# Modulation by scales ahead of the keys' weights, shifts by a bias row

## The diff under test

The units come in the order 4, 5, 6, 7 (scales), then the weights of head 0, then 0, 1, 2, 3 (shifts). `uTp` is multiplied by the scale alone. The first four groups of head 0 are computed before the shifts are there and stay in PSUM banks 0, 1, 6 and 7; the 9 "main" tiles are loaded, normalised and transposed in the same stretch, ahead of the 68 groups. What the shift adds is the same row for every token, shift times weights. It is computed with the shift column split into two bf16 parts, by 16 column-tiled products for each head, split by VectorE again into high and low parts, and added to each "pre" group by one more product with a matrix of ones. The gates of "pre" get theirs in the same way. The units use four places in SBUF where they used five, so the weights of head 1 wait for unit 3, the last one. The "pre" and "main" groups use four PSUM banks in turn.

```diff
-FIRST = [4, 0, 5, 1, 6, 2, 7, 3]
+FIRST = [4, 5, 6, 7, 0, 1, 2, 3]
 START = []
-for _e in ["T0", "T1", "T2", "T3", "M0", "T4", "T5", "C0", "M1", "T6", "T7", "C1", "P0", "M2", "C2", "M3", "C3", "P1",
-           "M4", "C4", "M5", "C5", "P2", "M6", "C6", "M7", "C7", "P3"]:
+for _e in ["T0", "T1", "T2", "T3", "M0", "T4", "T5", "C0", "M1", "T6", "T7", "C1", "P0", "P1", "M2", "C2", "P2", "M3", "C3", "P3",
+           "G0", "X1", "G1", "X2", "G2", "X3", "G3", "X4", "M4", "C4", "X5", "X6", "M5", "C5", "X7", "X8", "M6", "C6", "X0", "M7", "C7"]:
     START.append((_e[0], int(_e[1])))
-
-
-LN_AT = {2 * _p: _m for _p, (_g, _m) in enumerate(XSEQ[8:])}
-TR_AT = {_n + 1: _m for _n, _m in LN_AT.items()}
-MOD_AT = {8: 0, 16: 1}
+HELD = [0, 1, 6, 7]
+
+
+MOD_AT = {10: 0, 13: 1}
 ADH_AT = {6 + (12 * _q) // 5: (8 + _q // 2, _q % 2) for _q in range(24)}
 ADC_AT = {_n + 1: _i for _n, (_i, _half) in ADH_AT.items() if _half == 1}
-GPRE_AT = {s: s for s in range(5)}
+GPRE_AT = {3 + s: s for s in range(5)}
...
-    _unit(("ada", _i), ["R2", "W0", "W1", "R0", "R1"][_q % 5])
-_unit(("kv", 0), "R0")
+    _unit(("ada", _i), ["R2", "W0", "W1", "R1"][_q % 4])
+    if _q == 3:
+        _unit(("kv", 0), "R0")
 _unit(("kv", 1), "R1")
...
-                    e.wait_ge(wg_in.h, wg_in.at("wg"))
+                    e.wait_ge(dv.h, dv.at("gate_bias"))
...
+                    if grp == "pre":
+                        m = e.matmul(PSt[5][:, t * 8:(t + 1) * 8], lhsT=onesb[:, :], rhs=BG[:, :], start=False, stop=True)
+                    if t == 7:
+                        m.then_inc(PS.done[5], 1)
...
-        def kv_group(n):
+        def kv_bank(n):
+
+            return HELD[n] if n < len(HELD) else n % 4
+
+        def kv_products(n):
             kind, h, t = KVSEQ[n]
             src, c0, rows = src_cols(kind, t)
-            bank = n % 2
+            bank = kv_bank(n)
             bank_for(("kv", kind, h, t), bank)
             for k in range(KC):
-                m = e.matmul(PSt[bank][0:rows, :], lhsT=src[:, k, c0:c0 + rows], rhs=WT[SLOT[("kv", h)]][:, k, :], start=(k == 0), stop=(k == KC - 1))
+                m = e.matmul(PSt[bank][0:rows, :], lhsT=src[:, k, c0:c0 + rows], rhs=WT[SLOT[("kv", h)]][:, k, :], start=(k == 0), stop=(kind == "main" and k == KC - 1))
+                if kind == "main" and k == KC - 1:
+                    m.then_inc(PS.done[bank], 1)
+
+        def kv_bias(n):
+            kind, h, t = KVSEQ[n]
+            bank = kv_bank(n)
+            e.wait_ge(dv.h, dv.at(("bias", h)))
+            e.matmul(PSt[bank][:, :], lhsT=onesb[:, :], rhs=BH[h % 2][:, :], start=False, stop=True).then_inc(PS.done[bank], 1)
+
+        def shift_rows(h):
+            bank_for(("row", h), 5)
+            for k in range(KC):
+                r = 32 * (k % 4)
+                m = e.matmul(PSt[5][r:r + 32, :], lhsT=shHL[:, k, :], rhs=WT[SLOT[("kv", h)]][:, k, :], start=(k < 4), stop=(k >= KC - 4), tile_position=(0, r))
                 if k == KC - 1:
-                    m.then_inc(PS.done[bank], 1)
+                    m.then_inc(PS.done[5], 1)
+
+        def shift_gates():
+            e.wait_ge(wg_in.h, wg_in.at("wg"))
+            bank_for("row_gates", 4)
+            for k in range(KC):
+                r = 32 * (k % 4)
+                m = e.matmul(PSt[4][r:r + 32, 0:8], lhsT=shHL[:, k, :], rhs=wg[:, k, :], start=(k < 4), stop=(k >= KC - 4), tile_position=(0, r))
+                if k == KC - 1:
+                    m.then_inc(PS.done[4], 1)
...
+            elif what == "X":
+                e.wait_ge(dv.h, dv.at(("xn", "main", i)))
+                for half in range(2):
+                    transposes(("xT", "main", i, half), xn, NMISC if i == 0 else 128, half, 2 + half)
+            elif what == "G":
+                if i == 0:
+                    e.wait_ge(dv.h, dv.at(("modulated", 3)))
+                    wait_unit(("kv", 0))
+                kv_products(i)
...
-        e.wait_ge(dv.h, dv.at(("modulated", 3)))
+        e.wait_ge(dv.h, dv.at("shHL"))
+        shift_rows(0)
+        shift_gates()
...
-            if kind == "pre" and t == 0:
+            if kind == "pre" and t == 0 and h > 0:
                 wait_unit(("kv", h))
+                shift_rows(h)
...
-            kv_group(n)
-            if n in TR_AT:
-                m = TR_AT[n]
-                e.wait_ge(dv.h, dv.at(("xn", "main", m)))
-                for half in range(2):
-                    transposes(("xT", "main", m, half), xn, NMISC if m == 0 else 128, half, 2 + half)
+            if n >= len(HELD):
+                kv_products(n)
+            if kind == "pre":
+                kv_bias(n)
...
-            for u in (q, 4 + q):
-                drained(("adaT", u))
+            drained(("adaT", 4 + q))
             for k in range(4 * q, 4 * q + 4):
-                e.tensor_scalar(out=uTp[:, k, :], in0=uTp[:, k, :], scalar1=modT[:, 1, k, 0:1], scalar2=modT[:, 0, k, 0:1], op0=ALU.mult, op1=ALU.add).then_inc(*step(("modulated", q)))
+                e.tensor_scalar(out=uTp[:, k, :], in0=uTp[:, k, :], scalar1=modT[:, 1, k, 0:1], scalar2=None, op0=ALU.mult).then_inc(*step(("modulated", q)))
+
+        def shift_columns():
+            for q in range(4):
+                drained(("adaT", q))
+            sh = modT[:, 0, :, 0]
+            for c in (0, 2):
+                e.tensor_copy(out=shHL[:, :, c], in_=sh).then_inc(*step())
+            own()
+            for c in (0, 2):
+                e.tensor_tensor(out=shHL[:, :, c + 1], in0=sh, in1=shHL[:, :, c], op=ALU.subtract).then_inc(*step("shHL"))
+
+        def split_rows(dst, src, bank, key):
+            e.tensor_copy(out=dst, in_=src).then_inc(*step())
+            own()
+            e.tensor_scalar(out=dst, in0=dst, scalar1=CON[:, C_SIGN:C_SIGN + 1], scalar2=None, op0=ALU.mult).then_inc(*step())
+            own()
+            e.scalar_tensor_tensor(out=dst, in0=src, scalar=CON[:, C_LOW:C_LOW + 1], in1=dst, op0=ALU.mult, op1=ALU.add).then_inc(PS.drained[bank], 1)
+            drained(key)
+
+        def shift_bias(h):
+            if h >= 2:
+                done(("kv", "pre", h - 2, 7))
+            done(("row", h))
+            split_rows(BH[h % 2][:, :], PSt[5][:, :], 5, ("row", h))
+            e.nop().then_inc(*step(("bias", h)))
+
+        def gate_bias():
+            done("row_gates")
+            split_rows(BG[:, :], PSt[4][:, 0:8], 4, "row_gates")
+            e.nop().then_inc(*step("gate_bias"))
...
-                done(last_group(("ada", FIRST[5])))
+                done(last_group(("ada", FIRST[4])))
...
-        for i in FIRST[6:]:
+        for i in FIRST[5:7]:
...
-        e.wait_ge(unit_in[SLOT[("ada", FIRST[6])]].h, unit_in[SLOT[("ada", FIRST[6])]].at(("ada", FIRST[6])))
+        e.wait_ge(unit_in[SLOT[("kv", 0)]].h, unit_in[SLOT[("kv", 0)]].at(("kv", 0)))
```

More of the change, by code:

```diff
@@ L30 @@
 C_ID, C_ONE, C_TRI, C_NEGCT, C_BM, C_SEL, C_SELA = 0, 128, 256, 384, 512, 528, 545
-NCON = 562
+C_SIGN, C_LOW = 562, 563
+NCON = 564
 S_SNEGC, S_SNEGCT, S_SNEGB, S_STRI = 0, 64, 128, 192
@@ L47, in make_consts @@
     c[:, C_SELA:C_SELA + 17] = sel / ALPHA
+    c[:, C_SIGN] = np.where(i % 32 < 2, 1.0, np.where(i % 32 < 4, -1.0, 0.0))
+    c[:, C_LOW] = (i % 32 >= 2) & (i % 32 < 4)
     s = np.zeros((64, 256), np.float32)
@@ L298, in build_once @@
     ADArow = sbuf("ADArow", [128, 512], F32, where=cst_off + 4096)
+    shHL = sbuf("shHL", [128, KC, 32], BF16, where=cst_off + 4096)
+    BH = [sbuf("BH%d" % i, [128, 512], BF16, where=cst_off + 5120 + 1024 * i) for i in range(2)]
+    onesb = sbuf("onesb", [128, 128], BF16, where=cst_off + 7168)
+    BG = sbuf("BG", [128, 8], BF16, where=cst_off + 7424)
     nst = sbuf("nst", [128, 4, 2], F32)
@@ L588, in gates @@
                         src, c0 = (uTp, t * 128) if grp == "pre" else (uT, MC0 + 128 * t)
-                        m = e.matmul(PSt[5][:, t * 8:(t + 1) * 8], lhsT=src[:, k, c0:c0 + 128], rhs=wg[:, k, :], start=(k == 0), stop=(k == KC - 1))
-                        if t == 7 and k == KC - 1:
-                            m.then_inc(PS.done[5], 1)
+                        m = e.matmul(PSt[5][:, t * 8:(t + 1) * 8], lhsT=src[:, k, c0:c0 + 128], rhs=wg[:, k, :], start=(k == 0), stop=(grp == "main" and k == KC - 1))
+                    if grp == "pre":
+                        m = e.matmul(PSt[5][:, t * 8:(t + 1) * 8], lhsT=onesb[:, :], rhs=BG[:, :], start=False, stop=True)
+                    if t == 7:
+                        m.then_inc(PS.done[5], 1)
             elif step == 1:
@@ L1360, in vector_program @@
         e.memset(sT[:, KC * 17:KC * 17 + 16], 0.0)
+        e.memset(shHL[:, :, :], 0.0)
+        e.memset(onesb[:, :], 1.0)
         for c0, after in ((16, 1.0), (64, 1.0), (32, 1.0 / ALPHA), (80, 1.0 / ALPHA)):
@@ L1367, in vector_program @@
                 ln("pre", i, 128)
+            elif what == "X":
+                ln("main", i, NMISC if i == 0 else 128)
             elif what == "C":
@@ L1371, in vector_program @@
                 modulate_before(i)
```

(14 more changed lines are left out.)

## What the kernel has to compute

```python
mod = silu(c) @ w_ada + b_ada                     # six vectors of D_MODEL = 2048
sh1, sc1, g1, sh2, sc2, g2 = split(mod, 6)
u = _layernorm(x) * (1.0 + sc1) + sh1
p = u @ w_in                                      # [bg | cg | hc | q | k | v | o | gates]
log_i, log_f = gates + b_gate                     # log_f = log_sigmoid
hm = mlstm(q, k, v, log_i, log_f)                 # matrix memory, causal over positions
y = concat([B * dwconv3(C * h), sigmoid(o) * layernorm(hm)]) @ w_out
x = layernorm(ALPHA * x + (1 + g1) * y) * ln1_g + ln1_b
# then the channel sub-layer: modulate (sh2, sc2), w_up, conv, silu * g, w_down, (1 + g2), layernorm
```

## The kernel as it stood

| what | value |
|---|---|
| measured time, median of 3 runs | 2238.45 us (2231.9 to 2462.64) |
| time of the profiled execution | 2219.71 us |
| span of its slowest core | 2218.2 us |
| PE busy over the span | 1937.0 us (87%) |
| PE busy in 0 to 50, 50 to 100, 100 to 150, 150 to 200 us | 5.59, 19.93, 11.28, 15.39 us |
| PE busy in 200 to 225, 225 to 250, 250 to 300 us | 24.28, 18.32, 45.13 us |
| DMA share in the same seven stretches | 1.05, 1.11, 1.16, 0.87, 0.37, 0.99, 0.69 |
| first product of the stage after the 68 groups | 512.66 us |

### Its profile

The page is one execution under the profiler, slowest core; times in us unless marked ns, Lnnn a source line. Parts: engine busy times, 40 slices in busy tenths (PEclk is TensorE's granted clock), DMA queues, the critical chain, the costliest instruction groups (busy, mean ns, idle before and its releaser), DMA issues.

```text
span 2218.2 us, 33894 instructions; the slowest of 8 cores (2189.4 to 2218.2 us)
## 1 busy us (share of the span) xinstructions
PE 1937.0 (87%) x11670; PEld 1067.0 (48%) x11670; DVE 894.3 (40%) x1821; ACT 504.1 (23%) x1155; POOL 252.1 (11%) x381
## 2 busy tenths in 40 slices
PE   1325889999999998888777999999999999999997
PEld 1213444445555555444334666666666664444443
DVE  3303531002655555556773433434434431221157
ACT  2102321224344443521344111111111110000000
POOL 1100001001001010102230101111001110101000
PEclk9999999999999999999898999999999999999999
DMA  9996889784948597684367548877525545379486
GB/s 192 190 164 114 162 116 132 98 113 56 161 81 143 100 162 134 118 166 144 115 135 123 75 62 115 115 102 94 72 38 77 77 71 98 68 151 180 99 188 219
DMA packets 311350, 267.26 MB, mean 120 GB/s; under 512 B 59720, under 2 KB 296072, under 8 KB 305160
## 3 DMA queue, kind: packets, MB, share of 16 engines
q0 software_dynamic: 256720, 157.33, 53.9%
q1 hardware_dynamic: 54464, 107.76, 15.7%
HBM read 379.07 MB, written 43.31 MB: 190 GB/s over the span
## 4 chain that ended last, share of the span: by engine, by line
PE 70%; DVE 8%; DMA 8%; issue 5%; ACT 4%; another core or an unknown queue 3%; DVEq 1%; POOL 0%; SPq 0%; ACTq 0%; POOLq 0%
PE ps L925 28%; PE ps L987 14%; PE ps L655 9%; PE ps L688 9%; PE ps L671 2%; DMA XT<-xp 2%; ACT uT L1659 2%; DMA D<-w_down 2%; PE ps L575 1%; DMA R2a<-w_ada 1%; DMA R2b<-w_ada 1%; PE ps L711 1%; DMA C0f<-C 1%; PE ps L550 1%
## 5 line engine op out<-in xcount | busy, mean ns | idle before, releaser
L987 PE MATMUL ps<-D,zT 128*128 128x512 bf16 (+1 forms) x1584 | 346.9, 380 | 11.1 <-DMA D<-w_down 9.6
L688 PE MATMUL ps<-uT,R 128*128 128x364 bf16 x1920 | 330.7, 327 | 0.0
L925 PE MATMUL ps<-uT,WB 128*128 128x364 bf16 x1728 | 267.9, 316 | 0.0
L925 PE MATMUL ps<-uT,WC 128*128 128x364 bf16 x1728 | 267.9, 316 | 0.0
L987 PEld LDWEIGHTS ps<-D,zT 128*128 128x128 bf16 (+1 forms) x1584 | 155.0, 99 | 202.9 <-issue 26.0
L688 PEld LDWEIGHTS ps<-uT,R 128*128 128x128 bf16 x1920 | 183.6, 99 | 114.7 <-issue 15.9
L925 PEld LDWEIGHTS ps<-uT,WB 128*128 128x128 bf16 x1728 | 166.7, 97 | 100.6 <-issue 1.7
L925 PEld LDWEIGHTS ps<-uT,WC 128*128 128x128 bf16 x1728 | 167.1, 97 | 98.9
L655 PE MATMUL ps<-R,uT 128*128 128x512 bf16 (+1 forms) x576 | 132.4, 386 | 0.0
L1543 DVE TENSOR_SCALAR abuf<-abuf,small 128x4 f32<-128x4 f32 x44 | 10.1, 229 | 292.0 <-ACT abuf L1920 292.0
L541 PE MATMUL ps<-identb,xn 128*128 128x128 bf16 (+1 forms) x416 | 36.1, 253 | 103.3 <-DVE xn L1024 75.8
(11 more groups left out here) (320 smaller groups left out, 2236.0 us busy)
## 6 DMA issues: line engine op xcount, KB each, us to landing
WB<-w_up POOLq DMA_DIRECT2D x18, 1024.0 KB, 12.0
WC<-w_up POOLq DMA_DIRECT2D x18, 1024.0 KB, 11.5
R<-w_ada POOLq DMA_DIRECT2D x16, 1024.0 KB, 25.3
XT<-xp SPq DMA_DIRECT2D x16, 1024.0 KB, 12.6
R<-w_in POOLq DMA_DIRECT2D x16, 1024.0 KB, 20.0
C0f<-C SPq DMA_DIRECT2D x64, 256.0 KB, 5.7
o_sC<-C0f SPq DMA_DIRECT2D x64, 256.0 KB, 5.4
R2a<-w_ada POOLq DMA_DIRECT2D x12, 1024.0 KB, 12.9
```

The lines of the kernel that those rows point to most:

```text
L688: m = e.matmul(PSt[bank][:, 0:bn], lhsT=WT[SLOT[u]][:, k, c0:c0 + 128], rhs=uT[:, k, b0:b0 + bn], start=(k == 0), stop=(k == KC - 1))
L925: m = e.matmul(PSt[bank][:, 0:bn], lhsT=WT[SLOT[u]][:, k, c0:c0 + 128], rhs=uT[:, k, b0:b0 + bn], start=(k == 0), stop=(k == KC - 1))
L987: m = e.matmul(PSt[bank][0:rows, :], lhsT=zT[:, k0 + k, col_of(t):col_of(t) + rows], rhs=WT[SLOT[u]][:, k, :], start=(g == 0 and k == 0), ...
```

## On the chip

About level: a run takes 0.38% more time than it did.

The changed kernel takes 2242.22 us (median of 16 runs), the kernel before 2234.95 us beside it (16 runs). The ratio of the two is 1.0038, 95% interval 1.0027 to 1.0049: some 8.5 us, or 0.4%, slower. The medians also hold some disturbed runs, in which the cores of a die got a lower clock; the ratio, and every time and ratio further down, leaves them out.

A forecast was written before the change was run, and what follows sets the result against it. The front was taken as bound by its loads, the rest by TensorE. Terms 18 - 19 + 9 + 4 to 8 gave 12 to 16 us slower, taken as 8: 2246 us, range 2224 to 2270.

The forecast's parts named there:

- the waits for late loads: Key stage: head 1's weights start only after the last unit, so TensorE waits for loads, costing 4 to 8 us.
- Last unit at 220 us, by the amount of data: Front: more loads ahead of the last modulation unit make it land near 220 us instead of 180.
- The extra unit: Front: head 0's weights, loaded ahead of the last modulation unit, cost one more unit, 18 us.
- The tiles: Front: about seven tiles of x move ahead of the last unit, at 3.2 us of all DMA engines each, 22 us.
- 15 us from the last unit to the fifth group: After the last unit: only shift columns, bias row and gates remain, 15 us; fifth group near 235 us, 18 us late.
- The key stage behind the fifth group: Key stage: 19 us go, about 9 us of work and 4 to 8 us of load waits are added.
- What goes: Key stage: waits of 6.7 and 4.9 us for modulation and layer norm and seven 1.07 us transposes go, 19 us.
- The price of the added work: TensorE: 28 bias products at 0.22 us each and three more rows add about 9 us.
- From 12 to 16 us down to 8: Whole kernel: the summed loss of 12 to 16 us was taken as 8, as part of the tiles should hide in slack.
- The strongest other way: Front: tiles pass beside the units without delaying them, last unit lands near 200 us, kernel takes about 2226 us.

## Afterwards

### Why the prediction was right in its number and wrong in its steps

The forecast was 2246 us in a range of 2224 to 2270, 8 us above the kernel before; it came to 2242.22 us and a ratio of 1.0038, about 8.5 us more. The direction and the size held. The step on what delays the last modulation unit had the wrong mechanism, the stretch behind that unit was put too short, the waits for late loads were put too high, and the last step, from a sum of 12 to 16 us down to 8, had a reason that did not come true. That these came out at the measured number is in part luck.

**The main cause.** The kernel is slower by the work that the bias rows add to TensorE: it eats what the early groups and tiles give back. The change makes the part up to the last modulation unit 34.0 us longer (product at 208.2 us instead of 174.2, mean of eight cores, one chip) and gives back only 24.0 us between there and the end of the key stage, which ends at 515.4 us instead of 505.4; from then on TensorE bounds the kernel and the delay stays. Without the bias products and rows of heads 1 to 3 the stretch from the last unit to the end of the key stage took 8.5 us less, and the kernel 2221.73 and 2222.66 us (two runs) beside 2222.18 us of the kernel before. With the bias left out and the main tiles loaded earlier it took 0.9959 of the time of before.

**Last unit at 220 us, by the amount of data: wrong mechanism.** I had the last modulation unit delayed by the loads ahead of it: 18 us for the weights of head 0, as one more unit, and 22 us for seven tiles, as their share of the DMA engines. Neither is what happened.
- The extra unit. With seven tiles put back and the weights of head 0 still ahead, the last product came at 182.0 us, 4.5 to 7.8 us after the kernel before (177.5 and 174.2 us in its two traces), two tiles included. The 18.3 us between units had been a reading with the weights of heads 0 and 1 already queued beside them: in the kernel before the software queue moved 10.15 MB between 100 and 180 us, 4.8 units of 2.1 MB, where 18.3 us a unit makes 4.4, and the four halves of these weights, issued from 108.9 to 140.3 us, landed 52.3 us later at the median. A spacing under load was taken for the price of a unit. The queue's row in that stretch, core 7 of the kernel before (packets, MB, share of 16 engines):

```profile
q0 software_dynamic: 13567, 10.15, 97.3%
```

- The tiles. The last unit had landed by 194.6 us on the slowest core and was used at 211.25 us, right behind the transposes of the ninth tile. Nine tiles went through two buffers, two every 17 to 20 us, the first issued only when head 0's weights had landed, at 119.3 us. A load takes 12 us at the median and two layer norms of about 5 us follow before the buffers are free. Without the wait for head 0's weights, with the same bytes, the product came 6.5 to 10 us earlier.

The Trainium skill, "DMA: Bandwidth & Descriptors", section "Queues, rings and completion order", says that a DMA engine takes turns between the queue rows that have work, a packet at a time. The trace agrees: the tiles, on the hardware queue, land at a median of 11.7 us for 1 MB, while the two halves of the last unit are still under way on the software queue, for up to 86.3 us.

**15 us from the last unit to the fifth group: too little.** It is 21.9 us (208.2 to 230.1) against 37.1 before. Part of it is waits along the chain of shift columns, bias row and gates: on the slowest core TensorE waits 1.40, 2.29 and 2.41 us for VectorE in it. Part is TensorE's clock. In this stretch the granted clock is 0.50, the lower level of 1.2 GHz, after a front in which the engine worked in bursts of one group between waits for tiles; the 16 products of a unit take 1.90 us in it and took 1.05 us right behind a group at 165.12 us, and the fifth group, right behind the stretch, still takes 6.35 us instead of 3.62. The Trainium skill, "TensorE: Matmul & The Clock Gate", section "HAM oscillation — how this bites in real kernels", describes this: products in short bursts with waits between them start slow again each time. The trace agrees: 16 transposes right behind a wait take 1.86 us at 138.50, 158.19, 175.42 and 192.84 us, and 1.06 us behind a group at 164.13 us. The two errors cancel, by luck: the last unit came 34.0 us later instead of 40, the stretch behind it took 21.9 us instead of 15, and the fifth group was forecast 18 us late and was 18.8 us late.

**The key stage behind the fifth group.** I summed what goes (19 us of transposes and waits), what is added (9 us) and waits for loads (4 to 8 us) to a gain of 2 to 6 us; it is 8.8 us (294.1 to 285.3). What goes was right: TensorE's waits other than for half units fall from 14.8 to 3.1 us in the mean of the cores, and 7.3 us of transposes are gone, 19.0 us in all. The price of the added work was right too: 8.5 us measured for 8.3 reckoned in heads 1 to 3. The mis-sized term is the waits for late loads: all waits for half units together go from 3.3 to 3.6 us in the pair of traces (3.2 to 6.5 us in the two first traces), so 0.3 to 3.3 us where I had put 4 to 8. A kernel that loads the weights of head 1 early has no wait for the first half unit and is no faster (1.0037).

**From 12 to 16 us down to 8.** The terms add up to 12 to 16 us, or some 2250 to 2254 us; I took 8, because part of the tiles should hide in slack. They did not: it is their chain that set the last unit. The measured 8.5 us came from the waits for loads, which were smaller, so the 8 is near for another reason than mine.

**The strongest other way, 2226 us with the tiles passing beside the units and the last unit near 200 us.** The loads did come through in time for it (by 194.6 us on the slowest core), but the tile chain kept TensorE from using the unit.

Not settled: why loading the tiles early and head 1's weights early together gains no more than about 3 us (ratio 1.0026), beyond a wait for the eleventh half unit that rises from 3.1 to 4.6 us; and what part of the 4 us behind the key stage is more than the difference of two executions. Loading the tiles early gained about 3 us by itself and about 9 us on top of the bias left out; each ratio is sure to some 4 us, so it is not shown that the two gains are really unequal.

### What to carry to other kernels

Before work is moved ahead of a late load because the engines idle there, follow the chain of that work itself (buffers, load, vector work, transposes) and ask where it ends: an instruction in order behind it waits even if its own data has long landed. A trick that frees products from a late operand and adds a product to each group must win more than this product costs on the engine that bounds the rest; here 0.22 us in 24 groups and a pass of 1 us in each of three heads were worth 8.5 us, as much as the whole loss. And the spacing of loads in a trace is not the price of one more load where others are queued with them: here the spacing was 18.3 us and one more 2 MB load ahead cost 4.5 to 7.8 us.

### What the runs showed of the hardware

- The last units landed 10.1 us apart (their products start at 163.87, 173.93 and 184.04 us, each on its load) when nothing was queued behind them, in the changed kernel with seven tiles put back into the key stage, and 18.3 us apart in the kernel before, with the weights of heads 0 and 1 queued as well. In the former stretch the DMA share stood at 0.31 at a steady 52 GB/s, which is 0.5 MB in 10.1 us for a unit of 2.1 MB, so the rest of each unit had moved earlier. That would fit a part of the engines being behind and finishing alone, but no view here shows single engines. Stretches of core 7 there (us, busy us of PE, PEld, DVE, ACT, POOL, granted clock, DMA share, GB/s):

```profile
170.00:175.00 5.00, 1.07 (x12) 0.54 (x16) 0.00 (x0) 0.00 (x0) 0.00 (x0) 0.50 0.31 52
175.00:180.00 5.00, 2.69 (x16) 1.78 (x8) 0.23 (x1) 0.59 (x1) 0.00 (x0) 0.50 0.31 52
```

- The granted clock and the durations don't always tell the same. In the kernel before, the 16 products at 179.58 us took 1.90 us with the granted clock given as 1.00 from 150 to 200 us; the changed kernel shows the same 1.90 us at 0.50, and 1.05 us behind a group. Here the duration of a known instruction was the surer sign.
